# Placing the inverse rows of the gated delta rule on two engines, and moving the later chunks' rows into the chunk loop

## The chip, the cores and the metric

The kernel runs on all 8 cores of one Trainium2 chip. Every core runs the same program on its own part of the output columns; no core waits for another. The metric is the device time in microseconds (us) of the slowest core. Each core has five engines with queues of their own: TensorE (PE in the profile; its weight loads are PEld), VectorE (DVE), ScalarE (ACT), GpSimd (POOL) and SyncE (SP, which here only issues DMAs). An engine works its queue in order, and engines wait for each other on semaphores.

## The reference

Two transformer blocks are computed one after the other on a sequence of 512 positions with model width 1024. The change lies in the second block, in the gated delta rule with 8 heads of 128. Cut to what matters:

```python
L = strict_lower(k_beta @ k.T * decay)          # per head and chunk
T = inverse(eye + L)                            # unit lower triangular
v_corr, k_cumdecay = T @ v_beta, T @ (k_beta * exp(gc))
# then, chunk by chunk:
v_new = v_corr - k_cumdecay @ state
o = (q * exp(g)) @ state + attn_intra @ v_new
state = state * exp(g_last) + k_w.T @ v_new
```

Beside it the block has a projection `gate_sb`, `z`, `gate_gdn` and a branch of the other attention (`branch_sb`), whose weights are streamed through the same TensorE queue, and a short causal convolution of the queries.

## The kernel before, in words

The kernel uses chunks of 128 positions (TB = 4 chunks of the 512) and treats the 8 heads in two groups of 4 (index `c`), which gives SETUPS = 8 groups of four 128 x 128 matrices. The inverse is built in two steps. First the 32 x 32 blocks on the diagonal of all 32 matrices are inverted together on VectorE, with 128 x 1024 elements in one tile. Then two levels of block updates with matmuls (`off_blocks`, `updates`; levels 0 and 1) join 32 to 64 and 64 to 128.

How the parts are ordered around the change:

- GpSimd masks each group's matrix to its diagonal blocks (L1429, into `rows`). ScalarE copies these blocks into the tile `near` (`near_kept(s)`, L1290, four copies of 32 partitions for a group of heads, one for each quarter of the partitions). Before, `near_kept(7)` stands behind the eight copies of the turned values (`keep_turned_values(0)`, L1259).
- VectorE waits until all 8 groups are in `near`, transposes (L1595), runs 30 steps of two instructions each (L1601, L1602) and transposes back into `cutL` (L1603, stage `inverses_turned`). Right behind it in VectorE's queue stands the convolution of the queries (`conv_queries`, L1555 and L1557, 32 instructions), and its end is the stage `gq_conv`.
- ScalarE places the inverted blocks back into `rows` (`rows_of(tb)`, L1297: four copies of 32 partitions x 256, for both groups of a chunk). `rows_of(0)` comes first; `rows_of(1)` after the first level, `rows_of(2)` and `rows_of(3)` together after the second level's `keep_X(0, 1)`; behind these stands the copy into `nv` (L1334), on which `key_state(0)` of TensorE (L956) waits.
- TensorE meanwhile streams weight tiles (`fill(n)`: n tiles of two matmuls, L725). `fill(BLOCK_TILES)` with 20 tiles lies between `queries_turned` (L884) and `turn_rows_of(0, c)` (L1895), which waits for `rows_of(0)`. After that come `fill(2)`, `off_blocks` (L932), `fill(1)`, `updates` (L939), `fill(1)`, `turn_back`, `fill(2)`, `off_blocks`, `updates`, `fill(1)`, two short products of the queries (L893, L901), and then the chunk loop. The first tile of `branch_sb`, which is the `fill(1)` behind the first `off_blocks`, waits for `gq_conv`.
- The weight tiles come by SyncE in pairs of 1 MB into 4 buffers (L1786); pair p is issued when pair p - 4 has been used. Behind the last pair SyncE waits for `rows_in` to reach 4, then issues the 2 MB loads `tail_weights(3)`, `(1)`, `(0)` and the `gains`; `(4)` and `(2)` wait for points late in the chunk loop.
- In the chunk loop (tb = 0 to 3, n = tb + 1) TensorE runs `key_state(tb)` (L956), `turn_rows_of(n, c)`, `off_blocks(n, 0, c)`, and so on. ScalarE does `keep_T` (L1270, waits for the turned rows), `keep_X`, `keep_values`, `keep_turned_values(n)`, `keep_T`, `keep_X(n, 1)` and, for n < 3, `keep_turned_keys(n)` (L1259). `off_blocks(n, 0, c)` needs what `keep_T` copies.

Of the kernel before, what the change touches and what calls it, by code (L numbers as in the profile page):

```python
# [32 lines left out]
P = 128  # L33
# [5 lines left out]
ACT = mybir.ActivationFunctionType  # L39
# [6 lines left out]
TB = S // P  # L46
# [17 lines left out]
NB = 32  # L64
# [56 lines left out]
OWN_BANK = {"gate_sb": 1, "z": 0, "gate_gdn": 1, "branch_sb": 3}  # L121
OWN_AFTER = {"gate_sb": 1, "z": 2, "gate_gdn": 3}
EARLY_TILES = 2
BLOCK_TILES = 20
LEVEL_TILES = (2, 1, 1, 2, 1)
CHAIN_TILES = 3
CHAIN_BANK = 5
# [129 lines left out]
def build(nc, a, first=True, second=True):  # L257

    with ExitStack() as ctx:
# [8 lines left out]
        def stage(name):  # L268

            return sems(STAGE[name][0] + "_stage")  # L270
# [11 lines left out]
        B = {}  # L282
# [361 lines left out]
        v = nc.vector  # L644
# [41 lines left out]
        def second_pe(E, one_tile, rows_tile, turn, h_hi, h_lo):  # L686
# [192 lines left out]
            def queries_turned():  # L879

                E.at("fill_out", 2)
                E.at("gd_vb", 2)
                for h in range(8):
                    mm = pe.transpose(past4(2 + h // 4)[:, h % 4, :], B["gqr"][0:PAST + OWN, col(h)],  # L884
                                      ident[0:PAST + OWN, 0:PAST + OWN])
                mm.then_inc(stage("gq_turned"), 1)
# [19 lines left out]
            def fill(n):  # L906

                for _ in range(n):
                    name, k = next(own_tiles)
                    if k == 0 and name in OWN_AFTER:  # L910
                        E.at("fill_out", OWN_AFTER[name])
                    if name == "branch_sb" and k == 0:
                        E.after("gq_conv")
                    late = name == "branch_sb" and k >= KB - CHAIN_TILES
                    own_tile(TILE[name] + k, ps[CHAIN_BANK if late else OWN_BANK[name]], k,
                             (lambda k: B["ob"][:, k, :]) if name == "branch_sb" else own_x, (0, KB - CHAIN_TILES) if name == "branch_sb" else (0,),
                             (KB - CHAIN_TILES - 1, KB - 1) if name == "branch_sb" else (KB - 1,))

            def turn_rows_of(tb, c):

                E.at("rows_in", tb + 1)
                for x in range(4):
                    mm = turn(ps[Y_BANK[c]][:, col(x)], R(2 * tb + c)[:, x])
                mm.then_inc(sems("gd_Y"), 1)
# [62 lines left out]
            fill(EARLY_TILES)  # L987
            both(values_turned, 0)
            both(keys_turned, 0)
            queries_turned()  # L990
            fill(BLOCK_TILES)
            both(turn_rows_of, 0)
            fill(LEVEL_TILES[0])
            both(off_blocks, 0, 0)
# [165 lines left out]
        def second_act(E, eng, copy_tiles):  # L1160
# [111 lines left out]
            def keep_X(tb, lv):  # L1272

                for c in range(2):
                    E.at("gd_X", at_level(tb, lv, c))
                    act.activation(G[c]["X"], bank4(X_BANK[c]), ACT.Copy).then_inc(sems("gd_Xc"), 1)
# [9 lines left out]
            def near_kept(s):  # L1286

                E.at("gd_near", s + 1)
                for q in range(P // NB):
                    ins = act.activation(B["near"][quarter(q), 4 * s:4 * s + 4, :], R(s)[quarter(q), :, quarter(q)], ACT.Copy)  # L1290
                ins.then_inc(sems("near_kept"), 1)

            def rows_of(tb):

                n = slice(8 * tb, 8 * tb + 8)
                for q in range(P // NB):
                    ins = act.activation(B["rows"][quarter(q), n, quarter(q)],  # L1297
                                         B["cutL"][quarter(q), :, n].rearrange("p i n -> p n i"), ACT.Copy)
                ins.then_inc(sems("rows_in"), 1)
# [11 lines left out]
            near_kept(SETUPS - 3)  # L1311
            keep_past(1)
            near_kept(SETUPS - 2)
            keep_turned_values(0)
            near_kept(SETUPS - 1)
            keep_turned_keys(0)
            keep("gate_sb", B["msb"], ACT.Sigmoid)
            keep("z", B["zs"], ACT.Silu)
            E.after("inverses_turned")
            rows_of(0)  # L1320
            keep_T()
            keep_X(0, 0)
            rows_of(1)
# [4 lines left out]
            keep_T()  # L1328
            keep("gate_gdn", B["gg"], ACT.Sigmoid)
            keep_X(0, 1)  # L1330
            rows_of(2)
            rows_of(3)
            tile_ready(E, TILE["branch_sb"] + KB - 1 - CHAIN_TILES)
            act.activation(B["nv"][:], ps[OWN_BANK["branch_sb"]][:, :], ACT.Copy).then_inc(sems("fill_out"), 1)  # L1334
            for tb in range(TB):
                n = tb + 1
                if n < TB:
                    keep_T()
                    keep_X(n, 0)
                keep_values()  # L1340
                if n < TB:
                    keep_turned_values(n)
                    keep_T()
                    keep_X(n, 1)
                    if n < TB - 1:
                        keep_turned_keys(n)
            E.after("o_done")
# [94 lines left out]
        def second_dve(E, chain):  # L1442
# [155 lines left out]
            for j in range(1, NB - 1):  # L1598
# [2 lines left out]
                chain(v.tensor_tensor(grown, L[:, j + 1:NB, j:j + 1].to_broadcast(left), T[:, j:j + 1, 0:j].to_broadcast(left), ALU.mult))  # L1601
                chain(v.tensor_tensor(T[:, j + 1:NB, 0:j], T[:, j + 1:NB, 0:j], grown, ALU.subtract))  # L1602
            v.transpose(out=L, in_=T).then_inc(stage("inverses_turned"), 1)  # L1603

            def new_rows(tb, lv, c):

# [157 lines left out]
        def _(sp):  # L1764
# [18 lines left out]
            for p in range(PAIRS):  # L1783
# [3 lines left out]
                if p == 3:  # L1787
                    for n in range(OWN_FIRST + RAWS, OWN_FIRST + 2 * RAWS):
                        load_tile(n, n + 2 * PAIRS)
            sp.wait_ge(sems("rows_in"), TB)  # L1790
            tail_weights(sp, 3)
            sp.wait_ge(sems("tile_done"), OWN_FIRST + RAWS + 2 * PAIRS - 2)
            tail_weights(sp, 1)
            sp.wait_ge(sems("tile_done"), OWN_FIRST + RAWS + 2 * PAIRS)
            tail_weights(sp, 0)
            sp.wait_ge(stage("gq_turned"), STAGE["gq_turned"][1])
            for f in range(2):
                sp.dma_start(B["gains"][f * OWN:f * OWN + OWN, 0:S],
# [965 lines left out]
```

## Time and profile before

| | us |
|---|---|
| time of the kernel before, median of 3 runs | 1451.36 (1450.97 to 1451.5) |
| the profiled execution's own time | 1450.29 |
| its span on the slowest core (core 5) | 1448.5 |
| span of the eight cores | 1439.8 to 1448.5 |
| TensorE busy (share of the span) | 1283.8 (89%) |
| VectorE busy | 922.6 (64%) |
| ScalarE busy | 425.4 (29%) |
| GpSimd busy | 701.5 (48%) |

The profile is one execution, and its rows are those of one core; the slowest is core 5 unless a row's group says otherwise. Times in it are us from the core's first instruction. A row of the timeline gives start, length, engine, line, operation, what it writes and reads with the shape, the count where several are merged, and in brackets how long the engine was idle before it and what ended the wait. A matmul of 32-bit floats appears as two records, so a weight tile of two matmuls is "x4".

### The profile page before, as it was taken

The numbers are of one execution on the slowest core, as the hardware profiler recorded it, in microseconds if no ns is written. First come the engines' busy times: TensorE is split into PE (matmuls) and PEld (weight loads), VectorE is DVE, ScalarE is ACT, GpSimd is POOL, SyncE is SP. The second block draws the span as 40 slices with busy tenths as digits, with TensorE's granted clock in tenths as the row PEclk, the third lists the DMA queues.
The fourth block names the chain that finished last, engine by engine and source line by source line (L and its number), as shares of the span: only waits on it lengthen the run. The fifth ranks groups of instructions, "written<-read, shape, count | busy, mean of one in ns | idle before, by whom it ended". The sixth has DMA issues, their size and how long they took to land.

```text
span 1448.5 us, 16397 instructions; the slowest of 8 cores (1439.8 to 1448.5 us)
## 1 busy us (share of the span) xinstructions
PE 1283.8 (89%) x6127; PEld 943.9 (65%) x6127; DVE 922.6 (64%) x1439; ACT 425.4 (29%) x926; POOL 701.5 (48%) x430
## 2 busy tenths in 40 slices
PE   4999999999999999999999999999997998535665
PEld 2877787787677788888888786788852894201000
DVE  5799874553486999999621643264778233885443
ACT  3210553323322121121100320444152651333222
POOL 2555445663265777767766554544370330333231
PEclk9999999999999999999999999999999999765555
DMA  7222212321032232232232223321178535799997
GB/s 214 88 88 88 73 59 87 99 97 59 29 102 73 88 102 98 92 102 94 96 101 89 87 88 116 131 74 58 59 247 290 171 124 208 247 338 323 346 341 269
DMA packets 46895, 200.46 MB, mean 138 GB/s; under 512 B 4448, under 2 KB 5728, under 8 KB 38624
## 3 DMA queue, kind: packets, MB, share of 16 engines
q1 hardware_dynamic: 36176, 129.45, 27.1%
q0 software_dynamic: 9216, 67.11, 13.5%
q10 hardware_dynamic: 1424, 2.85, 0.7%
q8 instruction: 49, 0.80, 0.2%
q14 instruction: 30, 0.25, 0.1%
HBM read 199.13 MB, written 0.26 MB: 138 GB/s over the span
## 4 chain that ended last, share of the span: by engine, by line
PE 51%; DVE 23%; DMA 11%; issue 8%; POOL 4%; ACT 3%; DVEq 0%; ACTq 0%; POOLq 0%
PE banks L1846 10%; PE banks L1847 10%; PE banks L1848 10%; DMA sb_ring<-in_experts,sb_expert 10%; DVE sb_sq L2561 7%; DVE sb_tmp L2571 3%; DVE sb_sq L2559 2%; PE banks L725 2%; DVE sb_zL L614 2%; POOL sb_wL L1823 1%; PE banks L1156 1%; PE banks L1992 1%; PE banks L1895 1%; PE banks L455 1%; PE banks L932 1%
## 5 line engine op out<-in xcount | busy, mean ns | idle before, releaser
L1823 POOL TENSOR_TENSOR sb_wL<-sb_raw,sb_wH 128x1024 fp32r<-128x1024 f32 x159 | 386.5, 2431 | 402.1 <-PE banks L1848 372.3
L1846 PE MATMUL banks<-sb_hH,sb_wH 128*128 128x512 f32 x696 | 279.3, 401 | 6.9 <-DVE sb_hL L614 2.8
L1847 PE MATMUL banks<-sb_hL,sb_wH 128*128 128x512 f32 x696 | 272.7, 392 | 0.0
L1848 PE MATMUL banks<-sb_hH,sb_wL 128*128 128x512 f32 x696 | 272.6, 392 | 0.0
L1818 POOL TENSOR_SCALAR sb_wH<-sb_raw 128x1024 fp32r<-128x1024 f32 x159 | 201.9, 1270 | 54.9 <-DMA sb_raw<-in_weights 54.8
L1156 PE MATMUL banks<-sb_ring,sb_pick 128*64 128x512 f32 x256 | 106.6, 953 | 78.0 <-ACT sb_pick L1394 78.0
L1846 PEld LDWEIGHTS banks<-sb_hH,sb_wH 128*128 128x128 f32 x696 | 131.4, 189 | 41.9 <-issue 5.4
L1834 POOL DMA_INDIRECT sb_ring<-in_experts,sb_expert x64 | 65.4, 1021 | 177.7 <-PE banks L1156 101.5
L1848 PEld LDWEIGHTS banks<-sb_hH,sb_wL 128*128 128x128 f32 x696 | 131.7, 189 | 28.1
L1847 PEld LDWEIGHTS banks<-sb_hL,sb_wH 128*128 128x128 f32 x696 | 131.8, 189 | 27.1 <-issue 1.4
L2561 DVE SCALAR_TENSOR_TENSOR sb_sq<-sb_uab,sb_params,sb_sq 128x512 f32<-128x512 f32 x88 | 145.4, 1652 | 3.1
L1749 DVE SCALAR_TENSOR_TENSOR sb_tmp<-sb_ring,sb_htok 128x1024 f32<-128x1024 f32 x64 | 77.3, 1225 | 80.9 <-DMA sb_ring<-in_experts,sb_expert 80.7
L1156 PEld LDWEIGHTS banks<-sb_ring,sb_pick 128*64 128x64 f32 x256 | 19.3, 190 | 164.8 <-ACT sb_pick L1394 154.3
L2414 DVE SCALAR_TENSOR_TENSOR banks<-sb_cpad,sb_params,banks 128x512 f32<-128x512 f32 x120 | 88.1, 753 | 1.9
L1846 PE MATMUL banks<-sb_zH,sb_wH 128*128 128x512 f32 x176 | 68.7, 390 | 0.4 <-issue 0.3
L1848 PE MATMUL banks<-sb_zH,sb_wL 128*128 128x512 f32 x176 | 68.5, 389 | 0.0
L1847 PE MATMUL banks<-sb_zL,sb_wH 128*128 128x512 f32 x176 | 68.5, 389 | 0.0
L2297 ACT ACTIVATE sb_sq<-sb_sq 128x512 f32<-128x512 f32 x22 | 13.9, 633 | 156.6 <-DVE sb_sq L2561 156.6
L1420 POOL TENSOR_TENSOR sb_tmp<-sb_below,sb_consts 128x512 f32<-128x512 f32 x16 | 20.1, 1278 | 59.3 <-PE banks L932 59.3
L2584 DVE TENSOR_TENSOR sb_xT<-sb_xT,banks 128x512 f32<-128x512 f32 x8 | 5.5, 686 | 66.2 <-PE banks L1848 66.2
L1388 ACT ACTIVATE sb_gelu<-sb_dot 128x1 f32<-128x1 f32 x64 | 12.9, 202 | 99.5 <-DVE sb_tmp L1749 99.5
L2571 DVE TENSOR_TENSOR sb_tmp<-sb_sq 128x512 f32<-128x512 f32 x22 | 41.4, 1881 | 0.0
(463 smaller groups left out, 2401.9 us busy)
## 6 DMA issues: line engine op xcount, KB each, us to landing
sb_raw<-in_weights SPq DMA_DIRECT2D x173, 512.0 KB, 3.9
sb_pairs<-in_weights SPq DMA_DIRECT2D x17, 1024.0 KB, 10.3
sb_tA<-in_weights SPq DMA_DIRECT2D x4, 2048.0 KB, 15.9
sb_tB<-in_weights SPq DMA_DIRECT2D x2, 2048.0 KB, 12.5
sb_tC<-in_weights SPq DMA_DIRECT2D x2, 2048.0 KB, 10.3
sb_xT<-in_xT SPq DMA_DIRECT2D x2, 512.0 KB, 7.2
sb_xT<-in_xT ACTq DMA_DIRECT2D x2, 512.0 KB, 8.7
sb_memT<-in_memT SPq DMA_DIRECT2D x1, 1024.0 KB, 24.1
```

The source lines that it names most:

```text
L614: nc.vector.tensor_tensor(L, tmp[:, i % 4, 0:w], H.bitcast(F32), ALU.subtract).then_inc(sems(name), 1)
L1156: mm = pe.matmul(ps[6][f * OWN:f * OWN + OWN, :], B["pick"][:, n % 4, :], ring[:, n % RING, D + f * S:D + f * S + S], start=False, stop=(n ...
L1749: v.scalar_tensor_tensor(out=tmp[:, 2 * (n % 2):2 * (n % 2) + 2, :].rearrange("p a t -> p (a t)"), in0=ring[:, n % RING, 0:D], scalar=1.0, ...
L1818: nc.gpsimd.tensor_scalar(wH[:, n % HIS, :], raw[:, t % RAWS, :], 1.0, 0.0, ALU.mult, ALU.add).then_inc(sems("weights_hi"), 1)
L1823: nc.gpsimd.tensor_tensor(wL[:, n % LOS, :], raw[:, t % RAWS, :], wH[:, n % HIS, :].bitcast(F32), ALU.subtract).then_inc(sems("weights_lo" ...
L1834: pool.indirect_dma_start(out=ring[:, n % RING, :], out_offset=None, in_=a["experts"], in_offset=bass.IndirectOffsetOnAxis(ap=B["expert"][ ...
L1846: pe.matmul(out, hi, H, start=start, stop=False)
L1847: pe.matmul(out, hi, L, start=False, stop=False)
L1848: return pe.matmul(out, lo, H, start=False, stop=stop)
L2414: ins = v.scalar_tensor_tensor(out=sum_, in0=x, scalar=w, in1=sum_, op0=ALU.mult, op1=ALU.add)
L2561: ins = v.scalar_tensor_tensor(out=to, in0=u[:, k:S + k], scalar=PM("ffn_w", wcol + k), in1=to, op0=ALU.mult, op1=ALU.add)
L2571: v.tensor_tensor(tmp[:, n % 4, :], sq[:, 2 * s, :], sq[:, 2 * s + 1, :], ALU.mult).then_inc(sems("v_ready"), 1)
```

## The change

- ScalarE runs `near_kept(7)` ahead of `keep_turned_values(0)`.
- For chunk 0 the placing of the inverted blocks is split in two: for each group `c` ScalarE places the first two quarters (32 partitions x 128 each) and adds one to `rows_in`; VectorE places the last two and adds one to `rows_in_beside`. VectorE does this between the transpose back and the convolution of the queries.
- `rows_of(1)` stays in its place. `rows_of(2)` and `rows_of(3)` leave the place before `nv` and go into the chunk loop, between `keep_X(n, 1)` and `keep_turned_keys(n)` of n = 1 and n = 2.
- TensorE fills 6 tiles before `queries_turned` and 14 after it, where it filled none and 20.
- SyncE issues `tail_weights(1)` and `(0)` first, and `(3)` behind them when `rows_in` has reached 5 (the last of `rows_of`), ahead of the gains.

```diff
-BLOCK_TILES = 20
+BLOCK_TILES = (6, 14)
             def turn_rows_of(tb, c):
-                E.at("rows_in", tb + 1)
+                E.at("rows_in", c + 1 if tb == 0 else tb + 2)
+                if tb == 0:
+                    E.at("rows_in_beside", c + 1)
...
             both(keys_turned, 0)
+            fill(BLOCK_TILES[0])
             queries_turned()
-            fill(BLOCK_TILES)
+            fill(BLOCK_TILES[1])
             both(turn_rows_of, 0)
...
             near_kept(SETUPS - 2)
+            near_kept(SETUPS - 1)
             keep_turned_values(0)
-            near_kept(SETUPS - 1)
             keep_turned_keys(0)
...
             E.after("inverses_turned")
-            rows_of(0)
+            for c in range(2):
+                n = slice(4 * c, 4 * c + 4)
+                for q in range(P // NB // 2):
+                    ins = act.activation(B["rows"][quarter(q), n, quarter(q)],
+                                         B["cutL"][quarter(q), :, n].rearrange("p i n -> p n i"), ACT.Copy)
+                ins.then_inc(sems("rows_in"), 1)
...
             keep_X(0, 1)
-            rows_of(2)
-            rows_of(3)
             tile_ready(E, TILE["branch_sb"] + KB - 1 - CHAIN_TILES)
...
                     keep_X(n, 1)
+                    if n < TB - 1:
+                        rows_of(n + 1)
                     if n < TB - 1:
                         keep_turned_keys(n)
...
             v.transpose(out=L, in_=T).then_inc(stage("inverses_turned"), 1)
+            E.after("inverses_turned")
+            for c in range(2):
+                n = slice(4 * c, 4 * c + 4)
+                for q in range(P // NB // 2, P // NB):
+                    own = slice(NB * q, NB * q + NB)
+                    ins = v.tensor_copy(B["rows"][own, n, own], L[own, :, n].rearrange("p i n -> p n i"))
+                ins.then_inc(sems("rows_in_beside"), 1)
...
-            sp.wait_ge(sems("rows_in"), TB)
-            tail_weights(sp, 3)
             sp.wait_ge(sems("tile_done"), OWN_FIRST + RAWS + 2 * PAIRS - 2)
             tail_weights(sp, 1)
             sp.wait_ge(sems("tile_done"), OWN_FIRST + RAWS + 2 * PAIRS)
             tail_weights(sp, 0)
+            sp.wait_ge(sems("rows_in"), TB + 1)
+            tail_weights(sp, 3)
```

## Rows read from the trace of the kernel before

**Rows 1.** Spans and mean granted TensorE clock of the cores.

```profile
core 0: 1448.3 us, clock 0.928
core 2: 1445.9 us, clock 0.930
core 5: 1448.5 us, clock 0.928
```

**Rows 2.** ScalarE's timeline: start us, length us, then the operation.

```profile
1083.05 2.18 ACT L1259 ACTIVATE sb_gd<-banks,sb_ga 128x128 f32<-128x128 f32 x8
1085.07 1.25 ACT L1290 ACTIVATE sb_near<-sb_rows 32x128 f32<-32x128 f32 x4
1112.54 2.57 ACT L1297 ACTIVATE sb_rows<-sb_cutL 32x256 f32<-32x256 f32 x4 [8.07 <-DVE sb_cutL L1603]
1132.45 5.21 ACT L1297 ACTIVATE sb_rows<-sb_cutL 32x256 f32<-32x256 f32 x8
```

**Rows 3.** GpSimd's last masking of a group.

```profile
1082.69 1.27 POOL L1429 TENSOR_TENSOR sb_rows<-sb_below,sb_consts 128x512 f32<-128x512 f32 x1 [0.96 <-DVE sb_below L1585]
```

**Rows 4.** VectorE's timeline: first and last transpose, last instructions of the convolution.

```profile
1086.35 1.99 DVE L1595 STREAM_TRANSPOSE sb_cutL<-sb_near 128x1024 f32<-128x1024 f32 x1 [3.74 <-ACT sb_near L1290]
1111.26 1.25 DVE L1603 STREAM_TRANSPOSE sb_cutL<-sb_cutT 128x1024 f32<-128x1024 f32 x1
1120.76 0.92 DVE L1557 SCALAR_TENSOR_TENSOR sb_gqo<-banks,sb_params,sb_gqo 128x64 f32<-128x64 f32 x3
```

**Rows 5.** TensorE's timeline on core 5.

```profile
1085.37 0.69 PE L884 MATMUL banks<-sb_consts,sb_gqr 68*128 68x68 f32 x8 [1.61 <-ACT sb_gd L1259]
1112.20 1.08 PE L725 MATMUL banks<-sb_pairs,sb_hx 128*64 128x512 f32 x4 [1.16 <-DMA sb_pairs<-in_weights]
1115.17 1.97 PE L1895 MATMUL banks<-sb_consts,sb_rows 128*128 128x128 f32 x8 [1.89 <-ACT sb_rows L1297]
1117.07 3.68 PE L725 MATMUL banks<-sb_pairs,sb_hx 128*64 128x512 f32 x8
1122.97 1.08 PE L725 MATMUL banks<-sb_pairs,sb_ob 128*64 128x512 f32 x4
1138.42 3.65 PE L956 MATMUL banks<-sb_state,sb_gk 128*128 128x128 f32 x16 [1.06 <-ACT sb_nv L1334]
```

**Rows 6.** TensorE's timeline on core 0.

```profile
1123.33 1.08 PE L725 MATMUL banks<-sb_pairs,sb_ob 128*64 128x512 f32 x4 [1.43 <-DVE sb_gqo L1557]
1138.79 2.02 PE L956 MATMUL banks<-sb_state,sb_gk 128*128 128x128 f32 x16 [1.07 <-ACT sb_nv L1334]
```

**Rows 7.** Windows of core 5: stretch, length, busy by engine, granted clock, DMA share, GB/s.

```profile
1086.00:1087.00 1.00, 1.00 (x7) 0.43 (x8) 0.65 (x1) 0.96 (x5) 0.41 (x1) 1.00 0.00 0
1117.10:1120.70 3.60, 3.60 (x10) 0.76 (x9) 3.28 (x13) 0.60 (x1) 0.00 (x0) 0.50 0.89 320
```

**Rows 8.** The chunk loop on ScalarE, core 5: turned keys, then the next chunk's `keep_T`.

```profile
1155.56 2.17 ACT L1259 ACTIVATE sb_gd<-banks,sb_ga 128x128 f32<-128x128 f32 x8
1159.14 1.09 ACT L1270 ACTIVATE sb_sq<-banks 128x512 f32<-128x512 f32 x2 [1.40 <-PE banks L1895]
```

**Rows 9.** The chunk loop on TensorE, core 5.

```profile
1156.72 1.95 PE L956 MATMUL banks<-sb_state,sb_gk 128*128 128x128 f32 x16
1158.50 1.04 PE L1895 MATMUL banks<-sb_consts,sb_rows 128*128 128x128 f32 x8
1159.84 2.02 PE L932 MATMUL banks<-sb_sq,sb_tmp 128*128 128x128 f32 x16 [0.30 <-issue]
```

**Rows 10.** Single VectorE copies: times a line ran, min/median/max ns.

```profile
L1517 DVE COPY sb_decay_rows<-banks x1: 286/286/286, 982.5 to 982.5; 128x128 f32<-128x128 f32 x1
L1485 DVE COPY sb_ga<-banks x1: 192/192/192, 929.3 to 929.3; 128x32 f32<-128x32 f32 x1
```

**Rows 11.** SyncE's timeline: issues of loads.

```profile
1181.56 1.31 SPq L1755 DMA_DIRECT2D sb_tB<-in_weights  x1
```

**Rows 12.** TensorE's timeline, core 5: the first use of a late load.

```profile
1212.21 2.75 PE L725 MATMUL banks<-sb_tB,sb_mT 128*64 128x512 f32 x12
```

## The prediction

> **What bounds the kernel now.** I read the spans of all cores first [rows 1]: cores 5 and 0 end within 0.2 us of each other at 1448.5 and 1448.3 us, the next slowest is 2.4 us ahead. The time is a maximum over cores, so a step must shorten both, and I work out every step twice. TensorE is busy 89% of the span, so I then followed the stretch of the change, 1080 to 1200 us, through the timelines of the engines, and looked in each for the wait that ends last.
>
> The stretch hangs on VectorE. It waits 3.74 us for the last masked blocks, starts at 1086.35 and ends the inverse at 1112.51 [rows 4]. On core 5 TensorE has used its last of 20 weight tiles at 1113.28 and waits 1.89 us more, until ScalarE has placed the rows of chunk 0 (1112.54 to 1115.11) [rows 2, 5]. That is the stall that is easy to see. The second one is behind it: the first tile of `branch_sb` waits for the convolution of the queries, which VectorE ends at 1121.68 [rows 4]. On core 0 TensorE stood idle 1.43 us for exactly that and began at 1123.33 [rows 6]. On core 5 it began at 1122.97 [rows 5], 1.29 us after the convolution, only because it ran at half clock there: two tiles took 3.68 us [rows 5] and the granted clock reads 0.50 [rows 7], that is 1.2 of 2.4 GHz. The third stall is 1.06 to 1.07 us before `key_state(0)` on both cores, for the copy into `nv` [rows 5, 6].
>
> **The change, part by part** (negative is earlier; each against the profiled execution).
>
> *Masked blocks first.* GpSimd ends the last masking at 1083.96 [rows 3]; the four copies take 1.25 us behind the eight of the turned values [rows 2]. In the new order they start at about 1084.0 and end at 1085.25 instead of 1086.32, so VectorE starts 1.08 us earlier. The turned values come 2.2 us later (about 1087.4), and `queries_turned` waits for them (it already waits 1.61 us [rows 5]); the 6 tiles moved ahead of it, at about 1.0 us each (a single one reads 1.08 with its tail [rows 5]), cover TensorE to about 1089.6. Nothing is lost, but nothing arrives sooner at the point where VectorE decides either.
>
> *20 tiles as 6 + 14.* TensorE starts using tiles 2.3 us earlier (when its 1.61 us of idle time began, 1083.76, instead of 1086.06, when `queries_turned` ended [rows 5]). Pair loads were not being issued then: the window at 1086 shows a DMA share of 0.00 [rows 7], so the loads that follow may all be up to 2.3 us earlier and the last of the 20 tiles ends at 1111.0 (bounds 1111.0 and 1113.3). This is worth something only if TensorE isn't made to wait elsewhere, which the next part says it is.
>
> *The placing in halves.* ScalarE places 32 x 128 twice for a group; the like copies of the masked blocks take 0.31 us each (1.25/4 [rows 2]). The inverse ends at 1112.51 - 1.08 = 1111.43, the first group is there at 1112.1, and TensorE turns rows at 1112.2 instead of 1115.17: 3.0 us earlier on core 5. But VectorE's four copies stand in front of the convolution. No row shows a copy of 32 partitions on VectorE. A copy of 128 x 128 took 286 ns and one of 128 x 32 took 192 ns [rows 10], so four are between 0.8 and 1.15 us; I take 1.0, as each moves 128 elements per partition, plus 0.1 for the wait on VectorE's own transpose that wasn't there. The far upper end is ScalarE's price of 0.31 us, 1.25 in all; below zero they can't be. So the convolution ends 1.1 - 1.08, or 0.0 us, later or earlier than before (bounds -0.3 and +0.2). On core 0, which already waits for it, the gain of the opening is 0.0. On core 5 it is the 1.29 us of slack, so -1.3. The 3.0 us at the turn become idle time of TensorE in front of the tile of `branch_sb`.
>
> The Trainium skill ("VectorE: DVE Perf Modes", section "Two Vector instructions with no wait between them") says in a model that an instruction whose input or output begins in another group of 32 partitions than the last one's is held until all before it have ended. The four copies change that group each time; no row here shows it.
>
> *The clock at the longer wait.* On core 5 the order after the turn is: rows turned 1112.2 to 1113.1, two tiles to 1115.0, `off_blocks` to 1116.9, then nothing until 1121.7. That is 4.7 us idle (3.6 if the loads don't come earlier); on core 0 by the same steps 2 to 4.3. A wait of 1.89 us was followed by half clock [rows 5, 7], and so was one of 1.06 us behind short products on core 5, but not the equal one on core 0 (2.02 against 3.65 us for the same 16 records [rows 5, 6]). A wait of 4 us is well beyond both, so I expect half clock where the work resumes. The stretch at half clock in rows 7 lasts 3.6 us or more, and such a stretch costs half its length; the one behind `nv` cost 3.65 - 1.95 = 1.7 [rows 5, 9]. Part may lie in the idle time itself: I take +1.4 on both cores (bounds 0 and +3.0). Behind this point TensorE is busy without a gap to `nv`, so it is all on the path.
>
> The skill bears against the change here ("TensorE: Matmul & The Clock Gate", section "HAM oscillation — how this bites in real kernels"): waits between bursts of matmuls let the clock gate fall back, so the next burst runs cold. The rows agree as to the 1.89 us wait. By that rule the opening is a loss of about 1.4 us on core 0; with a clock that stays up it would be 0.0.
>
> *`nv` no longer behind two placings.* 5.21 us of placing leave [rows 2]; `nv` can go when its tile is done, and TensorE's two query products cover it. -1.07 on both cores. On core 5 the slow stretch behind the wait should go with it: another -1.7. If the products alone are enough to lower the clock, that stays.
>
> *The placings in the loop.* This is the largest term. In the loop ScalarE ends the turned keys at 1157.73 and is idle 1.40 us until `keep_T` at 1159.14 [rows 8]; TensorE's `off_blocks` starts 0.1 us after the first of these copies, with only 0.30 us of its own idle time [rows 9]. Four placings of 256 cost 5.21/2 = 2.6 us in a queue (2.57 by the four alone [rows 2]). They go in front of the turned keys, so `keep_T` starts at 1159.14 + 2.6 - 1.4 = 1160.3: 1.2 us late, twice (n = 1 and n = 2). Nothing of TensorE's can fill it, its queue is in order. +2.4 on both cores (bounds +2.0 and +2.6; the whole 5.2 only if the 1.4 idle were no cover). `turn_rows_of` itself is met, barely: placed at 1158.3, needed at 1158.50 [rows 9]. If it slips, +0.2 each.
>
> *Loads.* `tail_weights(3)` is issued some 38 us later, at about 1176, with the gains behind it, ahead of `(4)` and `(2)`, which wait until 1181 anyway [rows 11]. Its user, the `sb_tB` product, starts at 1212.21 [rows 12]. I cost it at nothing; if that cover were gone it would be one load.
>
> **The sum.** Core 0: 0.0 + 1.4 - 1.07 + 2.4 = +2.7, so 1451.0. Core 5: -1.3 + 1.4 - 1.07 - 1.7 + 2.4 = -0.3, so 1448.2. Core 2 would have to gain 2.4 us on core 0 to matter [rows 1]. The slowest is then core 0 with 1451.0, which is 2.5 over 1448.5. The profiled execution had 1450.29, or 1.79 beyond its span; the new one would have 1452.8. The median stands 1.07 over it: 1453.9, or +0.17%.
>
> **The rivals.**
> - *The loop's clock falls too.* The idle time before `off_blocks` grows from 0.30 to 1.5 us in two places, and one of 1.06 was enough on core 5. Against it: there it followed very short products, here it lies between dense matmuls. If it falls both times, +1.4 to +1.7 each: core 0 at +5.7, time 1457.0. It decides from the point where a wait of 1.5 us between dense matmuls lowers the clock. This is the slower side.
> - *The clock stays up at the convolution's wait.* Core 0 at +1.3; then the time is 1449.6 + 1.79 + 1.07 = 1452.5.
> - *The opening's gain goes through.* If the convolution isn't what TensorE waits for (its end moves up with the turn), core 0 gains 2.0 to 2.5, and if besides ScalarE's placings in the loop are covered, the rest is -1.07: core 0 at -3.3, core 5 lower, time 1448. For: the visible stalls are just those removed. Against: rows 6 and 8, on both counts.
> - *The late 2 MB load.* If `(3)`, `(4)` and `(2)` end after 1212, TensorE waits there: +2 or more. Three loads from 1176 have 36 us.
>
> **How the numbers follow.** Forecast 0.42 (its own range 1452.3 to 1455.3), loop's clock 0.18, clock stays up 0.20, gain goes through 0.12, late load 0.03, the loop alone cheaper (about 1450.5) 0.05. What counts as no change is 0.2%, 1448.5 to 1454.3. The forecast lies 0.6 inside and 0.4 outside, so slower is 0.17 + 0.18 + 0.03, near 0.37; faster 0.13; the rest 0.50. Range 1449.5 to 1456.8.
>
> **What would show it.** Right: VectorE's transpose starts 1.1 us sooner; TensorE turns rows with little wait but then idles 2 to 4.7 us for L1557 and resumes at half clock; no wait for `nv`; two waits of about 1.5 us before L932 in the loop, released by L1270. Wrong: the convolution ends over 0.5 us sooner; L932 of chunks 2 and 3 waits 0.3 as before; TensorE waits for sb_tB at 1212.

## The result and the profile after

The changed kernel takes 1456.2 us (median of 20 runs) against 1452.28 us for the kernel before, measured beside it. The ratio is 1.0031, with a 95% interval from 1.0019 to 1.0043: it is slower by 0.31%, or 4.5 us; the two medians differ by 3.9 us. Some executions of any of these kernels are slower, with a lower granted clock on the cores of one die or both; the ratios leave these out and the medians don't, so a ratio isn't the quotient of two medians. The forecast was +0.17%, a time inside the band of no change, so the sign was right and the size was short by nearly half: on the forecast's base of 1451.36 us the ratio gives 1455.9, beyond the forecast's own 1452.3 to 1455.3 and inside the full range.

Spans and granted clock of the kernel after; the profiled execution took 1461.07 us:

```profile
core 0: 1453.1 us, clock 0.928
core 4: 1459.3 us, clock 0.923
core 6: 1447.7 us, clock 0.928
```

The slowest core is now core 4, not 0 or 5 as in [rows 1]. It is late by more than the change: its last masking ends at 1091.71 us, 8 us after core 0's, at a point ahead of everything that the change makes longer or shorter. So single cores aren't compared by their spans here. The table gives instead, for each kernel, distances from the end of GpSimd's last masking (the end of the row in [rows 3], on each core its own), as means over the eight cores of the profiled execution. The output product is the first product with `sb_state` behind the chunk loop. The times are us:

| us | before | after |
|---|---|---|
| to the turn of chunk 0's rows | 31.23 | 28.44 |
| to the end of the convolution on VectorE | 37.71 | 37.99 |
| to the first `branch_sb` tile | 38.08 | 38.04 |
| from there to `key_state(0)` | 15.46 | 16.43 |
| from there to the output product | 56.27 | 57.73 |
| sum, last masking to output product | 109.81 | 112.21 |
| from there to the `sb_tB` product | 16.67 | 17.30 |
| last masking to the first product with an expert | 174.37 | 177.71 |

The first line is the success of the change: 2.8 us. Nothing of it is left two lines further down. TensorE's timeline after, core 4, answers to [rows 5, 6]; in brackets the idle time and what ended it:

```profile
1118.63 1.08 PE L725 MATMUL banks<-sb_pairs,sb_hx 128*64 128x512 f32 x4 [1.34 <-DMA sb_pairs<-in_weights]
1120.15 0.66 PE L1910 MATMUL banks<-sb_consts,sb_rows 128*128 128x128 f32 x4 [0.44 <-ACT sb_rows L1326]
1121.04 0.66 PE L1910 MATMUL banks<-sb_consts,sb_rows 128*128 128x128 f32 x4 [0.23 <-ACT sb_rows L1326]
1123.49 2.05 PE L934 MATMUL banks<-sb_sq,sb_tmp 128*128 128x128 f32 x16
1129.76 1.98 PE L725 MATMUL banks<-sb_pairs,sb_ob 128*64 128x512 f32 x4 [4.21 <-DVE sb_gqo L1565]
1131.66 3.78 PE L941 MATMUL banks<-sb_rows,sb_sq 128*128 128x128 f32 x16
1146.81 2.00 PE L958 MATMUL banks<-sb_state,sb_gk 128*128 128x128 f32 x16
```

The wait for the placed rows is down to 0.44 + 0.23 us. Behind it TensorE stands idle 4.21 us for `sb_gqo`, the convolution, and what follows runs at half speed: the tile takes 1.98 us for 1.08, and the updates 3.78 for 2.05. The wait ahead of `key_state(0)` is gone. The windows of core 4 say that this is the clock (stretch, length, busy by engine in the order PE, PEld, DVE, ACT, POOL, granted clock, DMA share, GB/s):

```profile
1125.50:1129.70 4.20, 0.04 (x1) 0.00 (x0) 3.81 (x15) 3.13 (x5) 1.73 (x2) 0.92 0.05 21
1129.80:1133.20 3.40, 3.40 (x11) 1.79 (x12) 0.00 (x0) 1.20 (x2) 0.00 (x0) 0.50 0.00 0
```

The first window is the idle stretch, at full clock but for its last 0.7 us or so (a mean of 0.92). The second is the resumed work: 0.50, or 1.2 GHz.

VectorE after, core 4, answers to [rows 4]:

```profile
1117.98 1.25 DVE L1611 STREAM_TRANSPOSE sb_cutL<-sb_cutT 128x1024 f32<-128x1024 f32 x1
1119.26 1.12 DVE L1617 COPY sb_rows<-sb_cutL 32x128 f32<-32x128 f32 x4
1128.78 0.92 DVE L1565 SCALAR_TENSOR_TENSOR sb_gqo<-banks,sb_params,sb_gqo 128x64 f32<-128x64 f32 x3
```

The four copies take 1.12 us, and the convolution ends at 1129.70, 0.06 us before TensorE's tile starts.

The chunk loop on ScalarE after, core 4, answers to [rows 8]. Behind it, TensorE's timeline of the same core has `off_blocks` of chunks 2 and 3, which answer to the last row of [rows 9]:

```profile
1162.31 2.65 ACT L1300 ACTIVATE sb_rows<-sb_cutL 32x256 f32<-32x256 f32 x4
1164.98 2.17 ACT L1262 ACTIVATE sb_gd<-banks,sb_ga 128x128 f32<-128x128 f32 x8
1166.99 1.13 ACT L1273 ACTIVATE sb_sq<-banks 128x512 f32<-128x512 f32 x2
```

```profile
1167.74 2.02 PE L934 MATMUL banks<-sb_sq,sb_tmp 128*128 128x128 f32 x16 [1.46 <-issue]
1185.46 2.02 PE L934 MATMUL banks<-sb_sq,sb_tmp 128*128 128x128 f32 x16 [1.43 <-issue]
```

Before, `keep_T` came after 1.40 us of idle time; now it comes with none, straight behind the placings and the turned keys. TensorE waits 1.46 and 1.43 us where it waited 0.30. The profile names "issue" as the end of these waits. That is a releaser it couldn't see: the start lies 0.15 us behind the end of the first of the two `keep_T` copies.

### The profile page after: what moved, and what is told of

Read it like the earlier page. It is cut to its first block, busy times and chain, and to the rows that moved or that the text cites. A ratio compares the mean times of both kernels' runs of the same rounds, so it can differ in the third digit from the quotient of the medians.

```text
span 1459.3 us, 16403 instructions; the slowest of 8 cores (1447.1 to 1459.3 us)
## 1 busy us (share of the span) xinstructions
PE 1289.6 (88%) x6127; PEld 950.5 (65%) x6127; DVE 927.8 (64%) x1443; ACT 424.0 (29%) x926; POOL 703.8 (48%) x430
## 4 chain that ended last, share of the span: by engine, by line
PE 52%; DVE 23%; DMA 10%; issue 8%; POOL 3%; ACT 2%; DVEq 0%; ACTq 0%; POOLq 0%
PE banks L1861 11%; PE banks L1863 10%; PE banks L1862 10%; DMA sb_ring<-in_experts,sb_expert 9%; DVE sb_sq L2576 7%; DVE sb_tmp L2586 3%; PE banks L725 2%; DVE sb_sq L2574 2%; POOL sb_wL L1838 1%; DVE sb_zL L614 1%; PE banks L2007 1%; PE banks L1159 1%; PE banks L455 1%; PE banks L1910 1%; PE banks L941 1%
```

## The experiments

Each run is read by its distances from the last masking, the means of eight cores. The times of runs that ran once scatter by several us and are given for completeness.

**The loop undone.** From the changed kernel:

```diff
             keep_X(0, 1)
+            rows_of(2)
+            rows_of(3)
...
-                    if n < TB - 1:
-                        rows_of(n + 1)
```

> The changed kernel with rows_of(2) and rows_of(3) taken out of the chunk loop and put back ahead of the copy into nv; all else as changed. Theory (the placings in ScalarE's queue delay keep_T by 1.2 us twice): the two waits of 1.45 us before off_blocks in the loop go back to 0.30, and the stretch from the first key_state to the output product falls from 57.7 to 55.5 us on each core (57.1 where the clock falls behind the wait for nv); the wait of 1.07 us before key_state(0) comes back, released by nv. Rival (the loop is slower for another reason, the later 2 MB load or the clock): the waits before off_blocks stay above 1 us.

Measured (1452.76 us, once): TensorE on core 0, the old wait for `nv` and the `off_blocks` of the loop.

```profile
1135.20 3.55 PE L958 MATMUL banks<-sb_state,sb_gk 128*128 128x128 f32 x16 [1.09 <-ACT sb_nv L1342]
1156.51 2.02 PE L934 MATMUL banks<-sb_sq,sb_tmp 128*128 128x128 f32 x16 [0.30 <-issue]
1173.10 2.02 PE L934 MATMUL banks<-sb_sq,sb_tmp 128*128 128x128 f32 x16 [0.30 <-issue]
```

The waits in the loop are 0.30 again. The stretch from `key_state(0)` to the output product is 55.46 us on five cores and about 57.0 on three, those whose clock fell behind the wait for `nv` (the 3.55 above for 2.02). It was 57.73 on all eight. So the placings cost 57.73 - 55.46 = 2.27 us, and the rival (a cause outside ScalarE's queue) is out. The wait for `nv` is back at 1.07 us.

**The same rows, in a place where ScalarE is idle.**

```diff
             own_square(whole(B["gqo"][:]))
+            rows_of(2)
+            rows_of(3)
             keep_T()
...
-                    if n < TB - 1:
-                        rows_of(n + 1)
```

> The changed kernel with rows_of(2) and rows_of(3) out of the chunk loop and into the 6.25 us that ScalarE idles between the square of the queries and the next keep_T. Theory: nothing is late there, so the waits before off_blocks in the loop are 0.30 us, the stretch from the first key_state to the output product is 55.5 us instead of 57.7, no wait for nv comes back, and the stretch from the branch_sb tile to key_state(0) stays at 15.7 to 17.1 us. Rival (the rows only move the delay): keep_T behind them comes late and the stretch to key_state(0) grows by 1 us or more.

Measured (1450.17 us, once): 55.44 us in the loop on all eight cores, no wait for `nv`, 16.50 from the tile to `key_state(0)` (16.43 in the changed kernel), the sum 109.98. Moving the placings away from `nv` was right, and the chunk loop was the wrong destination.

**VectorE's copies taken away.** ScalarE places all four quarters of a group, and VectorE's part of the queue goes with the wait for it:

```diff
-                if tb == 0:
-                    E.at("rows_in_beside", c + 1)
...
-                for q in range(P // NB // 2):
+                for q in range(P // NB):
...
-            E.after("inverses_turned")
-            for c in range(2):
...
-                    ins = v.tensor_copy(B["rows"][own, n, own], L[own, :, n].rearrange("p i n -> p n i"))
-                ins.then_inc(sems("rows_in_beside"), 1)
```

> The changed kernel with VectorE's four copies taken away; ScalarE places all four quarters, group by group (two signals as before). Theory (the convolution on VectorE decides the opening, not the turn of the rows): the turn starts 0.7 us later, but the convolution and with it the first branch_sb tile come 1.2 to 1.4 us earlier (36.7 instead of 38.0 us behind the last masking), and TensorE's wait there shrinks from 4.2 to about 2.4 us. Rival (the opening is set by when the rows are turned): the branch_sb tile comes 0.7 us later.

Measured (1454.27 us, once), TensorE on core 1:

```profile
1114.20 0.66 PE L1901 MATMUL banks<-sb_consts,sb_rows 128*128 128x128 f32 x4 [1.73 <-ACT sb_rows L1324]
1115.94 0.66 PE L1901 MATMUL banks<-sb_consts,sb_rows 128*128 128x128 f32 x4 [1.08 <-ACT sb_rows L1324]
1121.65 1.08 PE L725 MATMUL banks<-sb_pairs,sb_ob 128*64 128x512 f32 x4 [1.21 <-DVE sb_gqo L1563]
```

The turn comes later (29.27 for 28.44) and everything behind it earlier: the convolution ends at 36.66, which is 1.33 sooner, the tile starts at 36.7 to 36.9 on six cores, and `key_state(0)` comes at 51.40 for 54.48. The tile takes 1.08 us, full clock, and the stretch behind it is 14.23 on every core. TensorE's wait shrank to 1.21 on three cores, not the 2.4 I expected: I had left out that the second group's rows now also come late (the 1.08 above). On the other five there is no wait at all, because the clock fell to 0.50 at the two waits for the rows and TensorE got to the tile late, on two of them at 38.1 and 38.3. In the means, 0.9 of the 3.1 us is the tile's earlier start (37.18 for 38.04) and 2.2 is the clock behind it (14.23 for 16.43). So in the changed kernel the help of VectorE costs more than it brings: it is the engine that the next step waits for, and the longer wait for it costs TensorE its clock.

**TensorE kept busy in the wait.**

```diff
             both(off_blocks, 0, 0)
+            E.at("fill_out", 4)
+            for _ in range(4):
+                for x in range(4):
+                    k = B["gk"][:, x, 0:P]
+                    pe.matmul(ps[0][:, col(x)], k, k, start=True, stop=True)
             fill(LEVEL_TILES[1])
```

> The changed kernel with 16 more products of 128 x 128 on TensorE (about 3.9 us) between the first off_blocks and the branch_sb tile, into a free bank and read by nobody. Theory (the long wait for the convolution is what lowers the clock): the branch_sb tile stays at 38.0 us behind the last masking, but starts at full clock, 1.1 us for the tile instead of 1.97, and the stretch to key_state(0) falls from 15.7 to 17.1 us to 14.4 on all cores. Rival (the clock falls for what goes before, the starved tiles and the turns): the tile still takes 1.97 us and the stretch stays.

Measured (1454.49 us, once), TensorE on core 0:

```profile
1121.31 3.74 PE L1002 MATMUL banks<-sb_gk 128*128 128x128 f32 x32
1125.71 1.08 PE L725 MATMUL banks<-sb_pairs,sb_ob 128*64 128x512 f32 x4 [0.66 <-DVE sb_gqo L1570]
```

The tile starts when it did (38.03 to 38.07 on seven cores), but at full clock, and the stretch to `key_state(0)` is 14.23 us on all eight cores against 15.7 to 17.1. That prices the clock alone: 1.5 us on four cores, 2.9 on the other four, 2.2 in the mean. Work that nobody reads made the kernel's stretch shorter, 110.22 for 112.21.

**The tiles undone.**

```diff
-BLOCK_TILES = (6, 14)
+BLOCK_TILES = (0, 20)
```

> The changed kernel with all 20 tiles behind queries_turned again (0 + 20 instead of 6 + 14). Theory (VectorE decides): TensorE waits 3.6 us for the turned values instead of 0, its last tile before the turn comes about 3 us later and so does the turn (31 to 32 us behind the last masking), but the branch_sb tile stays at 38.0; its wait shrinks and with it the chance of half clock, so the stretch behind it is 14.3 to 17.1 us. Rival (the early tiles carry the gain): the branch_sb tile comes 1 us or more later.

Measured (1457.59 us, once), TensorE on core 6:

```profile
1089.56 1.14 PE L884 MATMUL banks<-sb_consts,sb_gqr 68*128 68x68 f32 x8 [3.84 <-ACT sb_gd L1262]
1120.34 1.09 PE L1910 MATMUL banks<-sb_consts,sb_rows 128*128 128x128 f32 x8
```

Here my theory was wrong in part. The wait for the turned values is 3.84 us where I had said 3.6, but the turn comes at 33.64 in the mean, not 31 to 32, since the loads behind it start later too: TensorE waits for a load ahead of its last tiles, and for no rows. The tile of `branch_sb` comes at 39.33, which is 1.3 us later than in the changed kernel and 1.4 behind the convolution's end. The rival holds for that: the early tiles do carry something. Yet without the long wait there is no half clock behind the tile: 14.23 us on all cores, and `key_state(0)` comes at 53.55, 0.9 sooner than in the changed kernel. Here an earlier arrival at a wait that isn't shortened was worth less than nothing.

**The wait itself taken away.** The `branch_sb` tile waits for the convolution only because it writes the bank that the convolution reads. It gets bank 0 instead, and `query_grams`, with VectorE's product that reads it, moves from bank 0 to bank 1:

```diff
-OWN_BANK = {"gate_sb": 1, "z": 0, "gate_gdn": 1, "branch_sb": 3}
-OWN_AFTER = {"gate_sb": 1, "z": 2, "gate_gdn": 3}
+OWN_BANK = {"gate_sb": 1, "z": 0, "gate_gdn": 1, "branch_sb": 0}
+OWN_AFTER = {"gate_sb": 1, "z": 2, "gate_gdn": 3, "branch_sb": 4}
...
-                    if name == "branch_sb" and k == 0:
-                        E.after("gq_conv")
...
-                E.at("fill_out", 4)
+                E.at("fill_out", 5)
...
-                    mm = pe.matmul(ps[0][:, h * OWN:h * OWN + OWN], B["gk"][:, h, S - P:S], B["gqo"][:, h, :], start=True, stop=True)
+                    mm = pe.matmul(ps[1][:, h * OWN:h * OWN + OWN], B["gk"][:, h, S - P:S], B["gqo"][:, h, :], start=True, stop=True)
```

> The changed kernel with the branch_sb tiles in PSUM bank 0 instead of 3 (and the products of the queries with the keys in bank 1 instead of 0), so that the first branch_sb tile waits for the copy of z and no longer for the convolution, which reads bank 3. Theory: the tile starts at about 34.0 instead of 38.0 us behind the last masking, with no wait and at full clock; the convolution now only holds up VectorE's own update before turn_back (a wait of about 1 us there); key_state(0) comes at about 49.5 instead of 54.5 us, and the output product at 107 instead of 112.2. Rival (something else, a load or ScalarE's queue, holds the tile or the next step nearly as long): key_state(0) at 52 or later.

Measured (1451.85 us, once), TensorE on core 1:

```profile
1116.11 1.08 PE L725 MATMUL banks<-sb_pairs,sb_ob 128*64 128x512 f32 x4
1120.76 1.09 PE L1908 MATMUL banks<-sb_consts,sb_rows 128*128 128x128 f32 x8 [0.58 <-DVE sb_rows L1623]
```

The tile comes at 33.7 to 34.1 on six cores (35.9 on two) with no wait, `key_state(0)` at 48.99 and the output product at 106.72: 5.5 us less than in the changed kernel, from a change of banks alone, with the loop's loss still in it. Of this 3.7 us is the tile's earlier start and 1.8 the stretch behind it, which keeps its full clock and now holds a short wait for VectorE's own update (the 0.58 above).

**All together.** The other bank; on ScalarE the placings of chunks 1 and 2 in the time before the convolution ends, that of chunk 3 behind `nv`, and none in the loop; and on VectorE half of the convolution behind the first level's new rows. The edits of the banks are those above; the others are:

```diff
             keep_T()
-            keep_X(0, 0)
             rows_of(1)
+            keep_X(0, 0)
+            rows_of(2)
+            keep_T()
+            keep("gate_gdn", B["gg"], ACT.Sigmoid)
+            keep_X(0, 1)
             E.after("gq_conv")
...
-            keep_T()
-            keep("gate_gdn", B["gg"], ACT.Sigmoid)
-            keep_X(0, 1)
...
+            rows_of(3)
             for tb in range(TB):
...
-                    if n < TB - 1:
-                        rows_of(n + 1)
...
-            for h in range(8):
-                ins = conv_queries(h)
-            ins.then_inc(stage("gq_conv"), 1)
+            for h in range(4):
+                conv_queries(h)
             both(new_rows, 0, 0)
+            for h in range(4, 8):
+                ins = conv_queries(h)
+            ins.then_inc(stage("gq_conv"), 1)
```

> The changed kernel with all that the runs so far point to: branch_sb tiles in the other bank; the convolution in two halves of 4 heads with VectorE's first updates between them; the silu of the queries behind keep_X(0, 1); rows_of(1) ahead of and rows_of(2) behind keep_X(0, 0), rows_of(3) behind nv, none in the loop. Theory: no step of TensorE waits over 0.5 us between the turn and the output product, key_state(0) comes at 48 us behind the last masking (54.5 changed, 53.5 before), the output product at 103.5 (112.2 and 109.8), and the time falls 5 to 7 us, 0.35 to 0.5%, below the kernel before. Rival (the cores' slowest is set by later stages, the loads of the experts above all, which take back what comes early): the product comes at 103.5, the time falls by less than 3 us.

Measured: 1447.97 us (median of 12) for 1453.14 beside it, ratio 0.9946 (0.9913 to 0.998). `key_state(0)` comes at 48.82 and the output product at 104.41, against 48 and 103.5 expected. TensorE on core 1, the tile, `key_state(0)` and two `off_blocks` of the loop:

```profile
1113.30 1.08 PE L725 MATMUL banks<-sb_pairs,sb_ob 128*64 128x512 f32 x4
1128.18 2.00 PE L956 MATMUL banks<-sb_state,sb_gk 128*128 128x128 f32 x16
1147.94 2.02 PE L932 MATMUL banks<-sb_sq,sb_tmp 128*128 128x128 f32 x16 [0.30 <-issue]
1164.54 2.02 PE L932 MATMUL banks<-sb_sq,sb_tmp 128*128 128x128 f32 x16 [0.30 <-issue]
```

The same kernel was measured a second time, with this expectation:

> The run with the split convolution once more, beside the one with the old opening: the time 5 us (0.3 to 0.45%) below the kernel before, key_state(0) at 48.6 to 49.7 us behind the last masking. Rival: the first measurement was luck, and the time is within 0.2% of the kernel before.

It was 1446.49 us for 1452.17, ratio 0.9951 (0.9929 to 0.9973), with `key_state(0)` at 49.04. It beats both kernels: the one before by 0.5% by the ratios and by 0.4% by the medians (5.2 and 5.7 us), and the changed one by some 0.8%, the quotient of the ratios, which weren't measured beside each other.

**With ScalarE alone placing chunk 0 in that version.** VectorE's copies and the wait for them go as in the earlier run:

```diff
-                for q in range(P // NB // 2):
+                for q in range(P // NB):
...
-                    ins = v.tensor_copy(B["rows"][own, n, own], L[own, :, n].rearrange("p i n -> p n i"))
-                ins.then_inc(sems("rows_in_beside"), 1)
```

> The run with the split convolution, and ScalarE placing all four quarters of chunk 0 (no copies on VectorE). Theory: with the convolution off TensorE's path the turn of the rows does decide, so here the split over two engines pays: the turn comes at 29.3 instead of 28.4 us and key_state(0) 0.5 to 0.9 us later than in the run with the split. Rival (VectorE still decides): key_state(0) comes as early or earlier.

Measured (1449.8 us, once): turn at 29.28, `key_state(0)` at 51.26, 2.4 us later and not 0.5 to 0.9. TensorE on core 1, and behind it the window of that core that follows the turn:

```profile
1114.09 0.66 PE L1901 MATMUL banks<-sb_consts,sb_rows 128*128 128x128 f32 x4 [1.92 <-ACT sb_rows L1322]
1115.82 1.12 PE L1901 MATMUL banks<-sb_consts,sb_rows 128*128 128x128 f32 x4 [1.08 <-ACT sb_rows L1322]
1116.87 3.02 PE L725 MATMUL banks<-sb_pairs,sb_hx 128*64 128x512 f32 x8
```

```profile
1117.50:1121.00 3.50, 3.50 (x18) 1.66 (x15) 0.00 (x0) 2.63 (x5) 0.00 (x0) 0.77 0.35 144
```

The two waits of 1.92 and 1.08 us lower the clock, so two tiles take 3.02 us. That is so on four of the eight cores. On the other four, core 4 among them, the first wait is 1.0 to 1.5 us and the clock stays up:

```profile
1114.33 0.66 PE L1901 MATMUL banks<-sb_consts,sb_rows 128*128 128x128 f32 x4 [1.42 <-ACT sb_rows L1322]
1116.06 0.66 PE L1901 MATMUL banks<-sb_consts,sb_rows 128*128 128x128 f32 x4 [1.07 <-ACT sb_rows L1322]
1116.64 1.94 PE L725 MATMUL banks<-sb_pairs,sb_hx 128*64 128x512 f32 x8
```

There the tile of `branch_sb` comes 1.7 us later than with VectorE's share, 0.85 for each group's rows; the 0.85 of the second group is what my expectation left out. What the other four lose beyond that is the clock. The same edit that saved 3.1 us with the wait for the convolution in place costs 2.4 without it.

**The old opening in that version.** The same bank, convolution and later placings, with the kernel before's 20 tiles, its masked blocks, its placing of chunk 0 by ScalarE in one go and its order of the loads. VectorE's copies and the counts that the waits ask for go back with it and aren't shown. From the version with everything together:

```diff
-BLOCK_TILES = (6, 14)
+BLOCK_TILES = 20
...
-            near_kept(SETUPS - 1)
             keep_turned_values(0)
+            near_kept(SETUPS - 1)
...
-            for c in range(2):
-                n = slice(4 * c, 4 * c + 4)
-                for q in range(P // NB // 2):
...
+            rows_of(0)
```

> The run with the split convolution, but with the opening of the kernel before: all 20 tiles behind queries_turned, the turned values ahead of near_kept(7), ScalarE alone placing chunk 0 in one go, the order of the 2 MB loads as before. Theory (the new opening gives its 2.8 us once nobody waits for the convolution): the turn comes at 31.2 us behind the last masking instead of 28.4, after a wait of 1 to 2.7 us that lowers the clock on about half of the cores, and key_state(0) at 51.5 to 53 instead of 48.8; the time lies 2.5 to 4 us above the run with the split. Rival (the new opening is worth nothing anywhere): key_state(0) within 0.5 us of 48.8.

Measured: 1450.24 us (median of 11) for 1452.17, ratio 0.9987 (0.9966 to 1.0007). In its profile cores 0, 1, 4 and 5 took some 65 us for the loop, at a lower clock than the others, so only cores 2, 3, 6 and 7 are read: turn at 31.2 to 31.8, `key_state(0)` at 51.0 to 52.5 for 48.8. The new opening is worth 2.2 to 3.7 us there, and 3.75 us by the two medians taken beside each other, though the intervals of the two ratios overlap a little. On the old opening the other edits alone (bank, convolution, later placings) aren't clear of no change.

## Why the prediction was right or wrong

**What bounds the kernel**: right. The convolution was what ended last: the runs with the bank changed and with VectorE's copies removed show it from both sides.

**Masked blocks first**: right. VectorE's first transpose starts 1.33 us behind the last masking for 2.39, which is 1.06 earlier where 1.08 was worked out. With the placing in halves the turn is 2.8 us earlier in the mean and on core 5, where 3.0 was worked out.

**6 + 14 tiles** ("worth something only if TensorE isn't made to wait elsewhere"): half right. The start of the loads, which I did name, counts for more than the wait allows: without the early tiles the turn comes 5.2 us later and the tile of `branch_sb` 1.3 us later, behind the convolution. But `key_state(0)` comes 0.9 us sooner then, since no half clock follows, so in the changed kernel the early tiles bring nothing.

**The copies**: I took 1.0 + 0.1 us and the convolution's end unchanged. They took 1.12, between a transpose that ends at 1119.23 and a convolution that starts at 1120.41, and in the mean its end moved by +0.28, a little past my bound of +0.2. The kernel before, core 5, shows what else was lost:

```profile
1112.43 0.24 DVE L1555 TENSOR_SCALAR sb_gqo<-banks,sb_params 128x64 f32<-128x64 f32 x1
```

The convolution began 0.08 us before the transpose [rows 4] had ended, 1.17 us behind its start; now it is 2.43. So the copies cost 1.26 us, and the convolution's first instruction, now behind copies in other partitions, starts 0.03 us after the last of them has ended. One copy takes 258 to 273 ns (median 264), close to the 286 ns of a full 128 x 128 copy [rows 10], and the next starts only when it has ended: four in 1.12 us are 0.28 apart. That is what the Trainium skill's model of held instructions says ("VectorE: DVE Perf Modes", section "Two Vector instructions with no wait between them"), and the trace agrees.

**The clock at the longer wait**: the mechanism was right, the term was the one mis-sized. I put 4.7 to 2 us of idle time and +1.4 us. The idle time was 4.03 to 4.24 on all eight cores, and the price 1.5 on four and 2.9 on four, 2.2 in the mean. I had allowed that a good part of the slow stretch lies in the idle time; the granted clock falls only in the last 0.0 to 0.8 us of it, and on half of the cores the slow stretch covered some 5.8 us of the resumed work, an estimate from the 2.9 us lost (half clock loses half of its length). The Trainium skill ("TensorE: Matmul & The Clock Gate", section "HAM oscillation — how this bites in real kernels") says that a wait between bursts of matmuls lets the clock fall, so that the next burst starts slow. The trace agrees: 0.50 behind the wait, and 14.23 us where TensorE was kept busy.

**`nv`**: right. The wait of 1.07 us is gone on each core, and with it the half clock that followed it in the kernel before on four cores. `key_state(0)` gains 1.23 us by it, as without a wait it starts 0.16 us before the query products have ended. The other half of what I wrote, that the short products alone may lower the clock, holds in other runs: in the kernel with everything together one core falls to half clock at `key_state(0)` (two in its second measurement), and with ScalarE alone placing chunk 0 in it four do, all without a wait for `nv` and with only 0.44 us of idle time ahead of the products.

**The loop**: right, waits of 1.45 for 0.30 twice; 2.27 us against 2.4 worked out. The rival by which the clock would fall there too is out: from `key_state(0)` to the output product no core differs from another by more than 0.1 us.

**The other rivals**: the clock didn't stay up at the convolution's wait, and the opening's gain didn't go through, since the convolution's end stayed where it was.

**The loads**: right. `tail_weights(3)` went out at 1182.71 with the gains right behind it, and the `sb_tB` product waited for nothing.

```profile
1182.71 0.37 SPq L1770 DMA_DIRECT2D sb_tB<-in_weights  x1
1183.12 1.22 SPq L1813 DMA_DIRECT2D sb_gains<-in_gains  x2
```

**The sum**: here a step failed that isn't an edit. I added the terms for core 0 and core 5 as though these two always ended last. Up to the output product these sums came out as +4.2 us on core 0, where I had +2.7, and 0.0 on core 5, where I had -0.3. That the +2.7 lies near the mean of all cores, below, is luck, as its term for the clock was too small. And over the 18 runs of the changed kernel that the ratio counts, seven of the eight cores were the slowest at least once. What holds is the mean of all: +0.28 - 0.32 (the slack of cores 1 and 5 above all) + 2.20 - 1.23 + 2.27 - 0.81 (the old half clock behind `nv`) = +2.4 us, the 112.21 - 109.81 of the table. By size, the term that I had too small is the clock behind the wait, 2.2 for 1.4. Another 0.63 us lies between the output product and `sb_tB`, on cores 0, 3, 4 and 7, the four that had lost 2.9 us before. The first line is core 0 of the changed kernel, the second core 3 of the kernel before:

```profile
1204.49 8.98 PE L725 MATMUL banks<-sb_tA,sb_ob 128*64 128x256 f32 x56 [0.78 <-ACT sb_ob L1359]
1196.59 7.95 PE L725 MATMUL banks<-sb_tA,sb_ob 128*64 128x256 f32 x56 [0.78 <-ACT sb_ob L1351]
```

The granted clock is 0.50 for longer there. In the other runs a core takes 15.0 to 17.9 us for this stretch, and which of them stays open. Another 0.3 us lies behind that. Together 3.3 us. The measured ratio, 4.5 us with 2.8 to 6.2 as its interval, takes that in, and the medians differ by 3.9; whether the last microsecond is real, for instance a maximum over cores that now differ more, these runs don't settle.

## What to carry to other kernels

When a stall is to be shortened, look for the next wait in the same queue first. If it hangs on the engine that gets the extra work, the time moves there, and a longer single wait can also cost TensorE its clock. Work moved out of one place needs a place where its engine is idle for at least its length, which the timeline shows; here 6.25 us were free in the opening and 1.4 in the loop, for 5.2 us of placings. And look for waits that exist only for a shared PSUM bank: taking this one away cost nothing that the trace shows and brought 5.5 us of the stretch in the changed kernel, more than any single move of copies. Beside the old opening, though, it and the moves with it weren't clear of no change.

## What the runs showed of the hardware

- A wait of 4.2 us was followed by half clock on every core of the changed kernel; TensorE lost 1.5 or 2.9 us there, in two groups of four cores with nothing in between. Waits of 1.45 us between dense matmuls in the loop didn't lower it: 57.69 to 57.77 us on all cores, in all five kernels with them. A wait of 1.07 us behind short products did on four of eight cores in the kernel before.
- One edit, VectorE's share of the placing, was a loss of 3.1 us up to `key_state(0)` in one surrounding and a gain of 2.4 in another; in both the granted clock behind the waits was part of it.
- VectorE's copy of 32 partitions x 128 elements takes 264 ns. ScalarE's takes 417 ns there, whether VectorE copies beside it (1.73 us for four) or not (3.43 for eight), against 0.31 us for the like copies of the masked blocks [rows 2].
